# Gate projections as two matmuls per input tile instead of three, and pooled projections cut to the history they average

### What is the reference?

```python
D_MODEL, SEQ, CHUNK, N_META = 2048, 2048, 64, 16
POOL_SIZES = (2, 4, 8, 16)          # one per group of 256 pooled channels

hn = rms_norm(h, norm_gain[i])
proj = hn @ w_in[i]                 # float32
q, k, v, g_attn, u_pool, g_pool = jnp.split(proj, splits, axis=-1)
a = swa_sink_attention(rope(q), rope(k), v, attn_sinks[i])
p = multiscale_pool(u_pool, pool_w[i], pool_scale[i])
mix = jnp.concatenate([a * jax.nn.silu(g_attn), p * jax.nn.silu(g_pool)], axis=-1)
h = h + mix @ w_out[i]

def trailing_mean(u, w):            # mean of the last w positions, w = 2, 4, 8 or 16 by group
    ...
def multiscale_pool(u, pool_w, pool_scale):
    ...
    pooled = jnp.stack([trailing_mean(ug[:, :, gi], w) for gi, w in enumerate(POOL_SIZES)], axis=2)
    y = jnp.einsum('blgc,gcd->blgd', pooled - ug, pool_w)
```

### Which lines change?

- `act_h` and `act_l` become two halves of one tensor `act`, side by side for each input tile, so that one access covers the high and the low input of the own 256 tokens.
- A gate tile multiplies the high weights once by these 512 columns, into two halves of a bank, and the low weights by the 256 high columns, into the first half: two matmuls per input tile instead of three.
- The evacuation of a gate tile has two instructions: VectorE adds the two halves of the bank, then multiplies by the norm row.
- A pooled tile multiplies 2, 4, 8 or 16 columns of history (by its window) instead of 16, and its evacuation and window sums start there.
- The second group of query transposes and the first scores come one unit later.

```diff
--- before.py
+++ after.py
@@ -166,8 +166,8 @@
 RSTD_AT = AT_Q1 + 2
 RSTD_ROW_AT = AT_Q1 + 4
 K_AT = AT_Q1 + 11
-Q_AT = (AT_Q1 + 9, AT_Q1 + 14)
-SCORES_AT = (29, 36, 44, 53)
+Q_AT = (AT_Q1 + 9, AT_Q1 + 15)
+SCORES_AT = (30, 36, 44, 53)
 PROBS_AT = {(c, v): SCORES_AT[c] + 5 + 3 * v for c in range(WINDOWS) for v in range(KVH)}
 ATTEND_AT = {(c, v): SCORES_AT[c] + 8 + 3 * v for c in range(WINDOWS) for v in range(KVH)}
 PV_AT = [max(ATTEND_AT[c, KVH - 1], GATE_END[A_TILES - 1] + 2) + 1 for c in range(WINDOWS)]
@@ -211,8 +211,8 @@
         xw_h = sb("xw_h", [P, EXTRA, UNIT], F32R, region)
         xw_l = sb("xw_l", [P, EXTRA, UNIT], F32R, region)
         region.close()
-        act_h = sb("act_h", [P, KT, COLS], F32R)
-        act_l = sb("act_l", [P, KT, COLS], F32R)
+        act = sb("act", [P, KT, 2, COLS], F32R)
+        act_h, act_l = act[:, :, 0, :], act[:, :, 1, :]
 
 
         region = ExitStack()
@@ -310,7 +310,7 @@
         v_moved, v_hi, v_lo = sem("v_moved"), sem("v_hi"), sem("v_lo")
         f_evac, u_sum, dif_ready, dif_hi, dif_lo = (
             sem("f_evac"), sem("u_sum"), sem("dif_ready"), sem("dif_hi"), sem("dif_lo"))
-        y_evac = sem("y_evac")
+        y_evac, g_halves = sem("y_evac"), sem("g_halves")
         s_done, s_chain, max_ready, exp_done, r_ready, p_norm = (
             sem("s_done"), sem("s_chain"), sem("max_ready"), sem("exp_done"), sem("r_ready"), sem("p_norm"))
         p_tp, pm_hi, pt_hi, pt_lo, pv_done, pv_evac = (
@@ -341,6 +341,9 @@
         def split_slot(n, base, extra):
             s = slot_of(n)
             return base[:, s, :] if s < W_RING else extra[:, s - W_RING, :]
+
+        def history(j):
+            return 2 << (j // 2)
 
         def pool_tile_sums(j):
 
@@ -455,7 +458,7 @@
                 if j > 0:
 
                     pool.wait_ge(dif_ready, j)
-                src, lo = u_buf[:, j % 2, :], 0
+                src, lo = u_buf[:, j % 2, :], HIST - history(j)
                 for k in range(j // 2 + 1):
                     d = 1 << k
                     if k > 0:
@@ -868,11 +871,15 @@
 
                     dve.wait_ge(dif_ready, j - 1)
                 if kind == "u":
-                    dst, src, factor = u_buf[:, j % 2, :], ps[:, m % 2, 0:UCOLS], rstd_row[:]
+                    lo = HIST - history(j)
+                    tt(u_buf[:, j % 2, lo:UCOLS], ps[:, m % 2, 0:UCOLS - lo], rstd_row[:, lo:UCOLS], ALU.mult
+                       ).then_inc(f_evac, 1)
                 else:
                     dst = mixed[:, j, :] if j < A_TILES else gate[:, j % 2, :]
-                    src, factor = ps[:, m % 2, 0:TOK], rstd_row[:, HIST:UCOLS]
-                tt(dst, src, factor, ALU.mult).then_inc(f_evac, 1)
+                    nc.vector.tensor_reduce(dst, ps[:, m % 2, :].rearrange("p (s c) -> p c s", s=2), AX_X, ALU.add
+                                            ).then_inc(g_halves, 1)
+                    dve.wait_ge(g_halves, j + 1)
+                    tt(dst, dst, rstd_row[:, HIST:UCOLS], ALU.mult).then_inc(f_evac, 1)
 
             def pooled(j):
 
@@ -1116,6 +1123,11 @@
                         last = mm(ps[:, t, :], own(act_l)(k, t), u_h[:, half, :], start=False, stop=False)
                 last.then_inc(unit_done, 1)
 
+            def gate_parts(bank, k, w_h, w_l):
+
+                mm(ps[:, bank, :], w_h, act[:, k, :, HALO:COLS], start=k == 0, stop=False)
+                return mm(ps[:, bank, 0:TOK], w_l, act_h[:, k, HALO:COLS], start=False, stop=k == KT - 1)
+
             def feature_unit(n, kind, j, i):
 
                 m = FEATURE_NO[kind, j]
@@ -1124,11 +1136,14 @@
                     pe.wait_ge(q_evac, TILES + m + 1)
                 elif i == 0:
                     pe.wait_ge(f_evac, m - 1)
-                cols = slice(U0 if kind == "u" else HALO, COLS)
+                cols = slice(HALO - history(j), COLS)
                 u_h, u_l = unit(n, P)
                 kn = UNIT // P
                 for kk in range(kn):
                     k = kn * i + kk
+                    if kind == "gate":
+                        last = gate_parts(m % 2, k, u_h[:, kk, :], u_l[:, kk, :])
+                        continue
                     last = parts(ps[:, m % 2, 0:COLS - cols.start], u_h[:, kk, :], u_l[:, kk, :], act_h[:, k, cols],
                                  act_l[:, k, cols], k == 0, k == KT - 1)
                 last.then_inc(unit_done, 1)
```

### Where does the old version spend its time?

The page is one execution under the profiler, slowest core; times in us unless marked ns, Lnnn a source line. Parts: engine busy times, 40 slices in busy tenths (PEclk is TensorE's granted clock), DMA queues, the critical chain, the costliest instruction groups (busy, mean ns, idle before and its releaser), DMA issues.

```text
span 342.8 us, 5616 instructions; the slowest of 8 cores (338.4 to 342.8 us)
## 1 busy us (share of the span) xinstructions
PE 328.2 (96%) x2225; PEld 304.4 (89%) x2225; DVE 223.9 (65%) x315; ACT 184.8 (54%) x333; POOL 59.6 (17%) x59
## 2 busy tenths in 40 slices
PE   4999999999999999999999999999999999999990
PEld 2799998889999999999999999999988888888890
DVE  0897955499677658485785859876856545555511
ACT  2887665663653733826647476664544363345412
POOL 0000587300000040042084502000000020020300
PEclk9999999999999999999999999999999999999997
DMA  6999974008687195365253534747776755746055
GB/s 166 343 332 309 317 226 170 7 0 181 201 294 246 63 270 176 109 170 154 108 185 124 184 113 139 210 157 256 204 217 201 226 188 184 236 164 214 0 122 122
DMA packets 19770, 62.46 MB, mean 182 GB/s; under 512 B 2720, under 2 KB 3488, under 8 KB 19616
## 3 DMA queue, kind: packets, MB, share of 16 engines
q1 hardware_dynamic: 19312, 61.83, 58.0%
q10 hardware_dynamic: 432, 0.27, 0.5%
HBM read 60.00 MB, written 2.10 MB: 181 GB/s over the span
## 4 chain that ended last, share of the span: by engine, by line
PE 78%; DVE 6%; DMA 5%; issue 4%; POOL 3%; ACT 2%; ACTq 0%; POOLq 0%; DVEq 0%
PE ps L1063 23%; PE ps L1064 23%; PE ps L1065 23%; DMA raw<-in_weights 3%; DVE wl L765 2%; DMA xt<-in_x_t 2%; PE ps L1200 1%; PE ps L1211 1%; PE ps L1213 1%; POOL sq_sum L436 1%; PE ps L1199 1%; ACT wh L502 1%; PE ps L1110 1%; PE ps L1113 1%; PE ps L1116 1%
## 5 line engine op out<-in xcount | busy, mean ns | idle before, releaser
L765 DVE TENSOR_TENSOR wl<-raw,wh 128x1024 fp32r<-128x1024 f32 x72 | 93.6, 1304 | 56.2 <-ACT wh L502 56.0
L1063 PE MATMUL ps<-act_h,wl 128*128 128x256 f32 (+1 forms) x384 | 110.1, 287 | 0.0
L502 ACT ACTIVATE wh<-raw 128x1024 fp32r<-128x1024 f32 (+1 forms) x76 | 77.7, 1037 | 59.4 <-DMA raw<-in_weights 36.6
L1065 PE MATMUL ps<-act_l,wh 128*128 128x256 f32 (+1 forms) x384 | 109.2, 284 | 0.0
L1064 PE MATMUL ps<-act_h,wh 128*128 128x256 f32 (+1 forms) x384 | 109.1, 284 | 0.0
L1063 PEld LDWEIGHTS ps<-act_h,wl 128*128 128x128 f32 x384 | 73.2, 191 | 0.2
L1064 PEld LDWEIGHTS ps<-act_h,wh 128*128 128x128 f32 x384 | 73.3, 191 | 0.0
L1065 PEld LDWEIGHTS ps<-act_l,wh 128*128 128x128 f32 x384 | 73.2, 191 | 0.0
L1063 PE MATMUL ps<-wh,act_l 128*128 128x512 f32 (+1 forms) x104 | 35.6, 342 | 0.0
L1064 PE MATMUL ps<-wh,act_h 128*128 128x512 f32 (+1 forms) x104 | 35.4, 341 | 0.0
L1065 PE MATMUL ps<-wl,act_h 128*128 128x512 f32 (+1 forms) x104 | 35.4, 341 | 0.0
(11 more groups left out here) (151 smaller groups left out, 522.7 us busy)
## 6 DMA issues: line engine op xcount, KB each, us to landing
raw<-in_weights SPq DMA_DIRECT2D x88, 512.0 KB, 4.6
h<-in_weights SPq DMA_DIRECT2D x12, 512.0 KB, 11.2
h<-in_x_own SPq DMA_DIRECT2D x4, 512.0 KB, 7.0
out<-h SPq DMA_DIRECT2D x8, 256.0 KB, 4.3
xt<-in_x_t SPq DMA_DIRECT2D x6, 256.0 KB, 12.8
raw<-in_weights SPq DMA_DIRECT2D x4, 256.0 KB, 6.1
halo_t<-in_x_halo_t SPq DMA_DIRECT2D x4, 256.0 KB, 12.6
fg<-in_fgain SPq DMA_DIRECT2D x1, 1024.0 KB, 7.7
```

The source lines that it names most:

```text
L502: return nc.scalar.activation(dst, src, ACT.Copy, scale=scale)
L765: tt(split_slot(n, wl, xw_l), raw_buf(n), split_slot(n, wh, xw_h).bitcast(F32), ALU.subtract).then_inc(w_low, 1)
L1063: mm(out_ap, x_l, y_h, start=first, stop=False)
L1065: return mm(out_ap, x_h, y_l, start=False, stop=last)
```

### How fast was the old version?

| what | value |
|---|---|
| time, median of 3 (lowest to highest) | 343.66 us (343.54 to 343.93) |
| the profiled execution: its time, its span | 344.65 us, 342.8 us (core 2; the cores' spans 338.4 to 342.8) |
| busy in the span: PE, DVE, ACT, POOL | 96%, 65%, 54%, 17% |
| matmuls and weight loads | 2225 each |
| chain of waits: share of PE | 78%, of it 23% on each of the lines 1063, 1064, 1065 |
| waits of PE by the profile | 4.0 us for the first input, 1.1 us before the warm-up, 0.6 us before the transposes of line 1174 at 97.45 us, for DVE's query low part (line 812) |
| granted TensorE clock, mean per core | 0.982 to 0.995 |
| matmuls 128x256 of gates, keys/values | 304 on each of the three lines, about 284 ns each |
| matmuls 128x272 of pooled tiles | 128 on each of the three lines, about 288 ns each |
| HBM read | 60.00 MB, 181 GB/s over the span |

### What was predicted before the run?

The prediction took TensorE to bound the kernel from about 70 us to the output tail. Gates (3.6 us), pooled tiles (0.8 to 1.4) and a removed wait (0.6) summed to 5.3 us: 343.7 - 5.3 = 338.4 us, range 336.3 to 340.8.

### Did it help?

The kernel now needs 0.75% less time.

The changed kernel takes 340.8 us (median of 5, 340.5 to 342.3) against 343.7 us for the kernel before in the same comparison. The ratio is 0.9925 with a 95% interval of 0.9899 to 0.9952, which is 2.6 us less (1.6 to 3.5). The ratio compares the means of the fast executions; one of the five of the kernel before ran in a slower state (364.2 us) and is left out of it. The forecast was a fall of 5.3 us, so the direction was right and the size was twice too large. The profiled execution took 340.6 us, with spans of the cores from 335.5 to 338.3 us.

The account below looks back on a forecast made before the run.

Parts of the forecast that it names:

- TensorE bounds the kernel, and time taken out of it reaches the end: From about 70 us to the output tail: TensorE busy 20.00 of 20 us in pooled tiles, so matmul savings shorten the kernel.
- A gate pair costs 226 + 120 = 346 ns instead of 360, so 3.6 us: Gate tiles: two matmuls replace three per input tile, saving 14 ns, 256 times, 3.6 us in all.
- Pooled tiles give 0.8 to 1.4 us: Pooled tiles: 3264 fewer history columns at 0.24 to 0.42 ns each save 0.8 to 1.4 us.
- The later transposes take away a wait of 0.6 us: Feature tiles: later query transposes remove TensorE's 0.6 us wait for VectorE's query low part, before the transposes at 97.45 us.
- the second exponentials: They wait for transposes one unit later, with a split behind them, leaving about a microsecond of slack.
- VectorE pays 11 us and hides it: Gate evacuations: about 11 us more VectorE work over 16 gates, hidden by nearly 5 us free of 20 and early weight splits.
- the 1.1 us in the sum: Pooled tiles' share of the forecast fall of 5.3 us, from their range of 0.8 to 1.4 us.

### Why was the prediction right in direction and wrong in size?

The main cause of the measured gain is that a gate has two matmuls per input tile where it had three. With the three put back alone, the stretch from the first gate to the output projection took 170.32 us instead of 168.12, 2.2 of the 2.6 us gained. The forecast was a fall of 5.3 us; step by step:

- **"TensorE bounds the kernel, and time taken out of it reaches the end": right.** From the first gate to the output projection TensorE went from 170.75 to 168.12 us, 2.63 us, and the time fell by 2.6 (ratio 0.9925).
- **"A gate pair costs 226 + 120 = 346 ns instead of 360, so 3.6 us": mechanism right, size wrong; this term missed most.** It measured 2.33 us. The two prices were read from rows of one width each, and were used for a stream that alternates between them. There the pair took 346.5 ns in some units and 353.5 ns in 149 of 256, at a granted clock of 1.00 in both; the 7 ns make about 1.0 of the 1.3 us that are missing here. With all gate matmuls at 512 columns every distance away from other blocks was 227 ns, so the input read in two segments is not what costs, and for 512 and 256 columns the surplus shows only where they are mixed. With the widths grouped by eight, the slower cadence vanished, but the first five wide matmuls behind narrow ones cost 27 ns together, and the gates took 89.84 us instead of 90.32. Mixing is not the whole account: in the kernel before, 19 of 128 units of 272 columns alone ran at 126.7 ns a matmul where the others ran at 123.3. What in the engine makes this, and what picks the cadence after a block, stays open.
- **"Pooled tiles give 0.8 to 1.4 us": right**, though hidden. With the scores and query transposes at their positions of before, the pooled tiles took 46.61 us against 47.92, 1.3 us less. In the changed kernel it is 0.5 us, because of the next point. The low end was reckoned with 0.24 ns a column, but 120 to 123 ns over 16 columns is 0.19 to 0.21, which makes it 0.6 to 0.7 us; the measured value lies inside either way.
- **"The later transposes take away a wait of 0.6 us": wrong twice.** The wait was that of one core of eight, the slowest in the profile, and after the change two cores, that one among them, waited 0.3 and 0.4 us. Yet the later positions made a wait: moving the first scores by one unit put VectorE's emptying of the attention bank behind a split that waits for new transposes, and TensorE stood 0.7 us on every core. Putting only the scores and query transposes back shortened the stretch by 1.04 us. The forecast had looked for this kind of harm in the second exponentials, and gave them about a microsecond of slack. What hangs on them was late by a little: GpSimd normalizes their probabilities after VectorE's sums, which now stand behind a split, and TensorE's transposes of them waited 0.17 us on every core. The larger wait, at the attention bank, was not looked for.
- **"VectorE pays 11 us and hides it": right in the main.** Its busy time rose from 223.9 to 235.0 us, a reduction took 684 ns. With three matmuls and the short evacuation back, TensorE's wait before the attention product stayed (0.46 us in the profile), so the evacuation did not make it. Before the query transposes two cores of the changed kernel waited 0.3 and 0.4 us for VectorE, and none with three matmuls and the short evacuation; with one profiled execution each, whether the longer evacuation made that wait is open.

The sum closes: 1.3 us less from the gates, 1.0 for what the positions cost, 0.6 for a wait that most cores never had, less 0.2 that the pooled tiles gave beyond the 1.1 us in the sum, is 2.7 us, the difference between 5.3 and 2.6.

### What carries over to other kernels?

Price a matmul by the distance between starts in a stream of the same mixture; here the sum of two one-width prices was about the least that a mixed pair took, and most pairs took 2% more. Look at more than one unit, too, as even one width had two prices. Where blocks of work sit at fixed positions in an engine's program, moving one also moves what depends on it: list, for each engine, what now stands in front of what, since a short instruction behind a waiting one held every TensorE for 0.7 us here, while 11 us of longer evacuations held at most two of eight, for 0.3 and 0.4 us. And look up a wait on all cores before it is counted as a gain: one page shows one core.

### What did the hardware show that was not expected?

- The price of a matmul is not linear in its columns. From units that follow another of their kind without a wait, in their faster cadence (unit time over its matmuls), 256 columns take 120.0 ns, 258 take 119.0, 260 take 118.6, 264 take 120.0, 272 take 123.3 and 512 take 226.7. So a matmul of 264 columns is as cheap as one of 256. Two of these widths have a slower cadence as well: 126.7 ns for 272 in the kernel before, and 120.0 for 260, in 14 of 32 units with the earlier positions. Timeline of PE of the changed kernel, core 0, eleven distances of 260 columns in 1.30 us:

```profile
150.01 0.28 PE L1070 MATMUL ps<-act,wl 128*128 128x260 f32 x1
...
151.31 0.28 PE L1072 MATMUL ps<-act,wh 128*128 128x260 f32 x1
```

- The Trainium skill, "TensorE: Matmul & The Clock Gate", section "Back-to-back issue gap", gives about 131 ns for a matmul of 512 columns in a sustained stream of weight loads and matmuls. For a matmul by itself it gives columns over 2.4 GHz plus 2.5 ns, by which 512 columns are an estimated 215.8 ns. This case measures 226.7 ns at 512 columns with a weight load for each, above both figures, and the measurement decides.
